# Attention inside a fused encoder layer: zero-padded queries for the scores, transposed probabilities stationary for the values

**Trace summary.** One profiled execution on the slowest core, in us unless ns is written; L12 is line 12 of the kernel. 1 busy time (PEld: TensorE's weight loads), 2 busy tenths in 40 slices (PEclk: granted clock), 3 DMA queues, 4 the chain that ended last, 5 costly groups with the idle time before them and its releaser, 6 DMA issues.

```text
span 4528.4 us, 73429 instructions; the slowest of 8 cores (4511.9 to 4528.4 us)
## 1 busy us (share of the span) xinstructions
PE 4249.4 (94%) x23630; PEld 2037.3 (45%) x24088; DVE 2258.3 (50%) x4199; ACT 1582.0 (35%) x3019; POOL 384.6 (8%) x610
## 2 busy tenths in 40 slices
PE   5899999997999999999999999999999999999897
PEld 2344444443444444444444444444444444444445
DVE  3554544553455554455455455455555555454443
ACT  2334233341333334333233433333333433434221
POOL 1100101010010100101010010101010010100100
PEclk9999999998999999999999999999999999999998
DMA  8687756654353534435353433535353343434546
GB/s 165 133 156 200 170 148 202 163 191 153 129 184 115 188 119 150 156 128 175 124 188 126 171 129 133 179 115 182 135 181 124 131 172 122 173 129 162 163 129 232
DMA packets 121412, 704.77 MB, mean 156 GB/s; under 512 B 13416, under 2 KB 17512, under 8 KB 60904
## 3 DMA queue, kind: packets, MB, share of 16 engines
q1 hardware_dynamic: 107632, 625.33, 39.8%
q0 software_dynamic: 13296, 67.38, 9.2%
q10 hardware_dynamic: 120, 7.34, 0.4%
HBM read 691.31 MB, written 83.39 MB: 171 GB/s over the span
## 4 chain that ended last, share of the span: by engine, by line
PE 87%; issue 4%; DVE 3%; DMA 3%; ACT 3%; another core or an unknown queue 0%; POOL 0%; DVEq 0%; SPq 0%; ACTq 0%; POOLq 0%
PE psd L365 52%; PE psd L372 22%; PE psS L391 4%; PE psO L431 4%; PE psT L410 3%; DMA wring<-wsc 1%; PE psd L380 1%; ACT pr L633 1%; DMA xbuf<-xp 1%; DMA wsc<-wring 1%; ACT junk L600 1%; ACT pT L641 0%; DVE nmx L770 0%; ACT sa L695 0%; DVE xT L744 0%
## 5 line engine op out<-in xcount | busy, mean ns | idle before, releaser
L365 PE MATMUL psd<-xT,wring 128*128 128x512 bf16 (+1 forms) x10589 | 2408.2, 376 | 73.6 <-DVE va L838 22.4
L365 PEld LDWEIGHTS psd<-xT,wring 128*128 128x128 bf16 x10880 | 1002.5, 98 | 1187.4 <-issue 131.7
L372 PE MATMUL psd<-wring,arena 128*128 128x512 bf16 x2814 | 662.0, 380 | 19.0 <-DVE arena L857 7.7
L633 ACT ACTIVATE pr<-psS,nmx 128x640 bf16<-128x640 f32 (+5 forms) x512 | 375.5, 733 | 842.9 <-DVE nmx L770 748.8
L853 DVE SCALAR_TENSOR_TENSOR sa<-sa,psd 128x512 f32<-128x512 f32 (+1 forms) x374 | 251.0, 671 | 559.9 <-ACT sa L695 435.1
L641 ACT ACTIVATE pT<-psT 128x640 bf16<-128x640 bf16 (+4 forms) x512 | 324.9, 635 | 538.6 <-PE psT L410 534.6
L767 DVE TENSOR_TENSOR psS<-psS,bias 128x256 f32<-128x256 f32 (+1 forms) x496 | 209.1, 422 | 434.2 <-PE psS L391 430.4
L695 ACT ACTIVATE sa<-psd 128x512 f32<-128x512 f32 (+1 forms) x374 | 217.6, 582 | 584.3 <-PE psd L365 523.2
L372 PE MATMUL psd<-wring,xT 128*128 128x512 bf16 x1683 | 389.6, 386 | 22.6 <-DMA wring<-wsc 18.4
L372 PEld LDWEIGHTS psd<-wring,arena 128*128 128x128 bf16 x2904 | 261.1, 98 | 317.7 <-issue 31.3
L770 DVE TENSOR_REDUCE nmx<-psS 128x1 f32<-128x640 f32 (+4 forms) x496 | 371.4, 749 | 52.9 <-DVE psS L767 2.3
(11 more groups left out here) (79 smaller groups left out, 2688.1 us busy)
## 6 DMA issues: line engine op xcount, KB each, us to landing
wring<-wsc SPq DMA_DIRECT2D x390, 1024.0 KB, 5.6
wring<-wsc SPq DMA_DIRECT2D x91, 768.0 KB, 4.7
wring<-wt POOLq DMA_DIRECT2D x52, 1024.0 KB, 10.4
xbuf<-xp SPq DMA_DIRECT2D x64, 512.0 KB, 8.1
yp<-xbuf SPq DMA_DIRECT2D x64, 512.0 KB, 6.7
xst<-xp SPq DMA_DIRECT2D x60, 512.0 KB, 8.5
wsc<-wring SPq DMA_DIRECT2D x26, 1024.0 KB, 10.6
wring<-wt POOLq DMA_DIRECT2D x11, 768.0 KB, 9.9
```

Source lines behind the costliest of these rows:

```text
L365: ins = e.matmul(psf[b].ap(0, [[1, g.n]]), lhsT=wu(k0 + kc, c0, 128), rhs=rhs.ap(kc * 512, [[1, g.n]]), start=(kc == 0), stop=(kc == nk - 1))
L372: ins = e.matmul(psf[b].ap(0, [[1, 512]]), lhsT=lhs.ap((k0 + kc) * 512 + sub * 128, [[1, 128]]), rhs=wu(kc, 0, 512), start=(first and kc = ...
L633: e.activation(out=pr[k % 2].ap(c0, [[1, w]]), in_=slot(g.t, k).ap(c0, [[1, w]]), func=AF.Exp, bias=nmx.ap(k % 2, [[1, 1]]), accum_out=rs. ...
```

**Old kernel.**

- time, median of 3 runs (lowest, highest): 4624.23 us (4522.96, 4660.61)
- profiled execution, slowest of 8 cores: 4528.4 us (cores 4511.9 to 4528.4)
- TensorE matmul busy: 4249.4 us, 94% of the span, 23630 instructions
- VectorE / ScalarE busy: 2258.3 us, 50% / 1582.0 us, 35%
- chain that ended last: PE 87%, issue 4%, DVE 3%, DMA 3%, ACT 3%
- TensorE granted clock, mean of core 0: 0.987
- scores L391, 1636 matmuls: 250.9 us busy
- transposes of probabilities L410, 2240 matmuls: 209.1 us busy
- values L431, 2240 matmuls: 220.7 us busy
- VectorE division L789 and reciprocal L786, 528 each: 193.2 us and 84.8 us busy

**Computes.**

```python
# BATCH 32, SEQ 2048, D_MODEL 1024, CHUNK 64, N_HEADS 8, HEAD_DIM 64, BAND_PAST 512, CONV_DIM 512, D_FF 2816
def band_attend(q, k, v, q_pos, k_pos, rel_bias):
    s = jnp.einsum('bqhd,bkhd->bhqk', q.astype(jnp.float32), k.astype(jnp.float32)) * (HEAD_DIM ** -0.5)
    rel = q_pos[:, None] - k_pos[None, :]
    bias = rel_bias[:, jnp.clip(rel, -MAX_REL, MAX_REL) + MAX_REL].astype(jnp.float32)
    qc = q_pos // CHUNK
    kc = k_pos // CHUNK
    allowed = ((k_pos[None, :] >= 0) & (kc[None, :] <= qc[:, None])
               & (kc[None, :] >= qc[:, None] - BAND_CHUNKS))
    s = jnp.where(allowed[None, None], s + bias[None], NEG_INF)
    p = jax.nn.softmax(s, axis=-1)
    return jnp.einsum('bhqk,bkhd->bqhd', p, v.astype(jnp.float32)).astype(v.dtype)

def mixer(xn, conv_prefix, attn_fn, w_in, w_conv, w_conv_out, w_attn_out, w_out):
    proj = xn @ w_in
    ...
    cb, cc, ch, q, k, v, ga, gb = jnp.split(proj, splits, axis=-1)
    cv, conv_state = causal_conv(cc * ch, conv_prefix, w_conv)
    ya = (cb * cv) @ w_conv_out
    ...
    o, new_k, new_v = attn_fn(heads(q), heads(k), heads(v))
    yb = o.reshape(B, L, ATT_DIM) @ w_attn_out
    merged = jax.nn.sigmoid(ga) * ya + jax.nn.sigmoid(gb) * yb
    return merged @ w_out, conv_state, new_k, new_v

def trunk(...):
    ...
        x = x + m
        x = x + swiglu(rmsnorm(x, g_ffn[l]), w_ff1[l], w_ff3[l], w_ff2[l])
    ...
    return rmsnorm(x, g_final), ...
```

**Patch.**

- The query tile `qT` becomes `qz`: for every head a 128-row copy in which the 64 rows of the other head of the pair are zero. The score matmul contracts over all 128 rows of `kT` and writes all 128 query rows. ScalarE writes q in two half-partition copies.
- The first 64 keys are now computed for all 128 queries; VectorE writes the mask value over the unwanted corner of the scores in every unit. One score piece fewer results in tiles that have a past.
- The values matmul takes the transposed probabilities (128x128) as its stationary operand and streams 64 columns of values, so the output stands by queries in `psO`.
- Step N goes from the long sequences. The sums are kept for eight heads, and VectorE divides the whole 128x512 output by them once per 128 queries, into `on`.
- A new step O turns that output with four transposes through `psT`, and ScalarE copies it into `oT`.

```diff
@@ -125,16 +125,20 @@
         return at
     last = len(segs) - 1
     if t < 0:
-        for k in range(35):
+        for k in range(36):
             p = min(last, (k * 27) // 32)
-            at[p] += [(name, k - d) for d, name in enumerate("SNTV") if 0 <= k - d < 32]
+            at[p] += [(name, k - d) for d, name in ((0, "S"), (2, "T"), (3, "V")) if 0 <= k - d < 32]
+            if k >= 4 and (k - 4) % 8 == 7:
+                at[p].append(("O", (k - 4) // 8))
         return at
     if t + 1 < SAMPLE:
         for k in range(32):
             p = (k * 23) // 8
-            for d, name in ((4, "V"), (3, "T"), (1, "N"), (0, "S")):
+            for d, name in ((4, "V"), (3, "T"), (0, "S")):
                 at[p + d].append((name, k))
-        order = {"V": 0, "T": 1, "N": 2, "S": 3}
+            if k % 8 == 7:
+                at[p + 5].append(("O", k // 8))
+        order = {"O": 0, "V": 1, "T": 2, "S": 3}
     else:
         for s, p in enumerate((0, 8, 24, 40)):
             at[p].append(("C", s))
@@ -150,13 +154,12 @@
 
 def score_pieces(g, s):
 
-    cuts = [0, 64, 512 - 128 * s, 512, 640] if g.ti else [512 - 128 * s, 512, 640]
-    cuts = sorted(set(cuts))
+    cuts = sorted({0, 512 - 128 * s, 512, 640} if g.ti else {512 - 128 * s, 512, 640})
     out = []
     for a, b in zip(cuts[:-1], cuts[1:]):
         rel = a - (512 - 128 * s)
         ring = g.half * 512 + rel if rel >= 0 else (1 - g.half) * 512 + 512 + rel
-        out.append((a, b - a, ring, 64 if b <= 64 else 128))
+        out.append((a, b - a, ring))
     return out
 
 
@@ -199,7 +202,7 @@
         junk = sbt("junk", [128, 1024], BF16)
         xT0 = sbt("xT0", [128, 8, 512], BF16)
         xT1 = sbt("xT1", [128, 8, 512], BF16)
-        qT = sbt("qT", [128, 4, 512], BF16)
+        qz = sbt("qz", [128, 4, 2, 512], BF16)
         kT = sbt("kT", [128, 4, 1024], BF16)
         kS = sbt("kS", [128, 4, 256], BF16)
...
@@ -207,6 +210,7 @@
         ubuf = sbt("u", [128, 4, 528], F32)
         zT = sbt("zT", [128, 4, 512], BF16)
         oT = sbt("oT", [128, 4, 512], BF16)
+        on = [sbt(f"on{i}", [128, 512], BF16) for i in range(2)]
         arena_h = es.enter_context(nc.sbuf_tensor("arena", [128, 8192], F32))
         gates = TT(arena_h, [128, 8192])
...
@@ -223,8 +227,8 @@
         keep = sbt("keep", [128, 64], F32)
         half = sbt("half", [128, 1], F32)
         nmx = sbt("nmx", [128, 2], F32)
-        rs = sbt("rs", [128, 2], F32)
-        ri = sbt("ri", [128, 2], F32)
+        rs = sbt("rs", [128, 16], F32)
+        ri = sbt("ri", [128, 16], F32)
         var = sbt("var", [128, 12], F32)
         vae = sbt("vae", [128, 12], F32)
...
@@ -386,24 +393,25 @@
                 open_bank(("S", k % 2 if g.t == 0 else 0), (s_ex, UB[g.t] + k + 1))
                 if g.prompt:
                     s, h = k // 8, k % 8
-                    hp, hc = 64 * (h % 2), h // 2
-                    for (col, w, ring, m) in score_pieces(g, s):
-                        ins = e.matmul(ps.ap(col, [[1, w]], pn=m),
-                                       lhsT=qT.ap(hc * 512 + s * 128, [[1, m]], p0=hp, pn=64),
-                                       rhs=kT.ap(hc * 1024 + ring, [[1, w]], p0=hp, pn=64), start=True, stop=True)
+                    hc = h // 2
+                    for (col, w, ring) in score_pieces(g, s):
+                        ins = e.matmul(ps.ap(col, [[1, w]]), lhsT=qz.ap(h * 512 + s * 128, [[1, 128]]),
+                                       rhs=kT.ap(hc * 1024 + ring, [[1, w]]), start=True, stop=True)
                 else:
                     s, p = k // 4, k % 4
-                    for hp in (0, 64):
-                        q = qT.ap(p * 512 + s * 64, [[1, 64]], p0=hp, pn=64)
-                        e.matmul(ps.ap(0, [[1, 512]], p0=hp, pn=64), lhsT=q,
-                                 rhs=kT.ap(p * 1024 + (s % 2) * 512, [[1, 512]], p0=hp, pn=64), start=True, stop=True)
-                        ins = e.matmul(ps.ap(512, [[1, 64]], p0=hp, pn=64), lhsT=q,
-                                       rhs=kS.ap(p * 256 + s * 64, [[1, 64]], p0=hp, pn=64), start=True, stop=True)
+                    q = qz.ap(p * 1024 + s * 128, [[1, 128]])
+                    e.matmul(ps.ap(0, [[1, 512]]), lhsT=q, rhs=kT.ap(p * 1024 + (s % 2) * 512, [[1, 512]]),
+                             start=True, stop=True)
+                    ins = e.matmul(ps.ap(512, [[1, 64]]), lhsT=q, rhs=kS.ap(p * 256 + s * 64, [[1, 64]]),
+                                   start=True, stop=True)
                 close(ins, "S", g.t, k)
 
             def turn_probabilities(g, k):
                 open_bank("T", (s_pt, UB[g.t] + k + 1))
-                e.wait_ge(s_p, UB[g.t] + k + 1)
+                if g.prompt:
+                    e.wait_ge(s_ex, UB[g.t] + k + 1)
+                else:
+                    e.wait_ge(s_p, k + 1)
                 p = pr[k % 2]
                 if g.prompt:
                     for j in range(0 if g.ti else 4 - k // 8, 5):
@@ -420,16 +428,15 @@
             def values(g, k):
                 if g.prompt:
                     s, h = k // 8, k % 8
-                    hp, hc = 64 * (h % 2), h // 2
                     if h == 0:
-                        open_bank("O", (s_oT, 4 * g.t + s + 1))
+                        open_bank("O", (s_on, 4 * g.t + s + 1))
                     e.wait_ge(s_pt, UB[g.t] + k + 1)
                     js = list(range(0 if g.ti else 4 - s, 5))
                     for j in js:
                         b = s - 4 + j
                         vb = g.half * 4 + b if b >= 0 else (1 - g.half) * 4 + 4 + b
-                        ins = e.matmul(psO.ap(hc * 128, [[1, 128]], p0=hp, pn=64),
-                                       lhsT=va.ap(vb * 512 + h * 64, [[1, 64]]), rhs=pT[k % 2].ap(j * 128, [[1, 128]]),
+                        ins = e.matmul(psO.ap(h * 64, [[1, 64]]), lhsT=pT[k % 2].ap(j * 128, [[1, 128]]),
+                                       rhs=va.ap(vb * 512 + h * 64, [[1, 64]]),
                                        start=(j == js[0]), stop=(j == 4), skip_group_check=True)
                 else:
                     s, p = k // 4, k % 4
@@ -447,6 +454,14 @@
                                    skip_group_check=True)
                 close(ins, "V", g.t, k)
 
+            def turn_outputs(g, s):
+                open_bank("T", (s_oT, 4 * g.t + s + 1))
+                e.wait_ge(s_on, 4 * g.t + s + 1)
+                for hc in range(4):
+                    ins = e.transpose(out=psT.ap(hc * 128, [[1, 128]]), in_=on[s % 2].ap(hc * 128, [[1, 128]]),
+                                      identity=ident.ap(0, [[1, 128]]))
+                close(ins, "O", g.t, s)
+
             def cached_keys(s):
                 e.wait_ge(d_kc, 16 * (s + 1))
...
@@ -469,10 +485,13 @@
                         if not g.prompt and k % 4 == 0:
                             e.wait_ge(d_vc[k // 4], 16)
                         values(g, k)
+                    elif what == "O":
+                        turn_outputs(g, k)
                     elif what == "C":
                         cached_keys(k)
 
             e.wait_ge(s_dset, 1)
+            e.wait_ge(s_zero, 2)
             for t in range(-1, NT):
                 g = geos[t] if t >= 0 else None
...
@@ -630,8 +649,13 @@
                             e.wait_ge(s_pe, PEN["T", g.t, k - 2])
                         c0 = 0 if g.ti or not g.prompt else 512 - 128 * (k // 8)
                         w = (640 if g.prompt else 576) - c0
+                        if g.prompt and k % 8 == 0 and 4 * g.t + k // 8 >= 2:
+                            e.wait_ge(s_ri, 4 * g.t + k // 8 - 1)
+                        if not g.prompt and k == 0:
+                            e.wait_ge(s_ri, 64)
+                        col = k % 16 if g.prompt else k % 2
                         e.activation(out=pr[k % 2].ap(c0, [[1, w]]), in_=slot(g.t, k).ap(c0, [[1, w]]), func=AF.Exp,
-                                     bias=nmx.ap(k % 2, [[1, 1]]), accum_out=rs.ap(k % 2, [[1, 1]])).then_inc(s_ex)
+                                     bias=nmx.ap(k % 2, [[1, 1]]), accum_out=rs.ap(col, [[1, 1]])).then_inc(s_ex)
                     elif what == "T":
                         e.wait_ge(s_pe, PEN["T", g.t, k])
                         if k >= 2:
@@ -645,11 +669,10 @@
                             e.activation(out=pT[k % 2].ap(0, [[1, 512]]), in_=psT.ap(0, [[1, 512]]), func=AF.Copy)
                             e.activation(out=pT[k % 2].ap(512, [[1, 128]], p0=hp, pn=64),
                                          in_=psT.ap(512, [[1, 128]], p0=hp, pn=64), func=AF.Copy).then_inc(s_pt)
-                    elif what == "V" and g.prompt and k % 8 == 7:
-                        s = k // 8
-                        e.wait_ge(s_pe, PEN["V", g.t, k])
-                        e.activation(out=oT.ap(s * 128, [[512, 4], [1, 128]]), in_=psO.ap(0, [[128, 4], [1, 128]]),
-                                     func=AF.Copy).then_inc(s_oT)
```

(53 more changed lines are left out.)

**Outcome.**

| | before | after |
|---|---|---|
| median of 5 runs (lowest, highest), us | 4525.4 (4522.96, 4660.61) | 4366.2 (4329.47, 4646.38) |
| profiled execution, span, us | 4528.4 | 4327.9 |
| matmul busy / idle of the span, us | 4249.4 / 279.0 | 4010.9 / 317.0 |
| TensorE waits that have a named releaser, us | 222.1 | 305.8 |

The ratio is 0.96, 95% interval [0.9529, 0.9671], over the fast runs; in the two slowest runs of the changed kernel, 4447.3 and 4646.4 us, one die was granted a clock of 0.89 to 0.95 and the other 0.98. The core spans of the profiled run lie between 4318.4 and 4327.9 us. The forecast of 4310 us lay 18 us under the profiled span.

The account below looks back on a forecast made before the run. TensorE time per attention unit was taken to bound the kernel: 0.49 us x 512 units = 250 us gained, less 16 us of transposes and 15 us of waits, net 219 us off 4528, about 4310 us, range 4235 to 4425.

Parts of the forecast that it names:

- Step 1: Whole kernel: TensorE, busy 94% of the span, sets the time; the normalisation taken from VectorE (193 us) gains nothing.
- Step 2: TensorE, scores and values: the four crossings into and out of the 64-wide shapes go, 0.38 us per attention unit.
- Step 3: TensorE, scores and values: the dropped score piece gives 0.05 us per unit, the shorter value stream 0.06.
- Step 4: Added work: 64 groups of four transposes, 16 us; waits for the shared transpose bank and new memset, perhaps 15 us.
- The way to a slower kernel: Crossings stay, memset lengthens the score chain (58 us), output turns hold the transpose bank (96 us): 4680 us; over 2% slower 0.03.

**Why the prediction was right in its result, and where its terms were off.**

**The main cause.** The kernel became 4.4% faster in the profiled execution (4528.4 to 4327.9 us) because TensorE no longer uses half of its array for scores and values. Each change of the array's form between two neighbouring matmuls cost about 0.1 us beyond the columns: on entering a half-array group, on leaving it, and once inside the scores, where a piece of 64 rows and 64 columns stood before pieces of 64 rows and 128 columns. Together these are 0.55 us (0.10 into the scores, 0.22 inside and out of them, 0.10 into the values, 0.13 inside and out of them) of the 0.68 us that a full unit, one with all its past keys, gained. Two runs show it by halves. With the values' stationary widened from 64 to 128 columns and the stream left as it was, the kernel took 4433.8 us, 94.6 less. With full-size scores alone it took 4428.9 us, 99.5 less.

The other 0.13 us of a unit is the shorter stream of the values, 64 columns instead of 128: their group takes 0.27 us to the projections with full-size weights and 128 columns, and 0.14 in the changed kernel. Neither of the two runs has it, and neither has the output turns. So it is partly chance that their gains add up to 194 us, close to the whole difference of 200.5: what they lack is one gain of some 50 us (0.13 us on 384 full units, an estimate) and the costs of the output turns.

The weights of a half-array group were not loaded ahead: its first load starts only with its first matmul, and in the widened run the loads' idle time of this kind fell from 233.5 to 48.9 us. Whether that late load costs the time, or is only the sign of a change of form that does, no run separates.

The Trainium skill, "TensorEngine Tiling (Array Packing)", Key Properties, says that a switch of the tiling mode drains TensorE. The traces agree as far as they show a cost at every change: eight projections are followed by half-width values 1.83 us after their start and by full-width ones 1.73 us after, and the score piece of 64 rows and 64 columns takes 0.14 us to the next of another form where its columns take 0.03. The Trainium skill, "TensorE: Matmul & The Clock Gate", Step-by-step, has weight loads pulled ahead of running matmuls where row groups do not conflict or a background buffer takes them. The trace agrees for full-size groups: the values' first load starts 0.22 us before their first matmul in the changed kernel, and together with it in the kernel before.

**Step 1, TensorE bounds the kernel, and VectorE's relief is worth nothing: right for the kernel before.** The division and reciprocals taken from the kernel before, matmuls untouched, left VectorE with 245 us less work and the time at 0.9988 of before [0.9961, 1.0016]. After the change TensorE waits more for VectorE (151.8 us instead of 77.9), and whether the relief is worth something there was not tested.

**Step 2, the four crossings of a unit (into and out of the scores and the values) cost 0.38 us and go: right.** The two entries were read at 0.10 us each and 0.10 us each is what went; the two ways out, put at 0.09, measure 0.10. There was a fifth crossing that the prediction did not see, inside the scores.

**Step 3, the rest of a unit, 0.11 us (one score piece 0.05, shorter value stream 0.06): too small, and the scores' part for a wrong reason.** The whole gain of a full unit was 0.68 us, not 0.49. Scores to projections fell from 0.49 to 0.27 us: 0.22, where 0.09 for leaving and 0.05 for the piece were forecast. The prediction put 0.13 us of the scores down to the number of pieces, and took 0.05 of it as won. In the kernel before, groups of three pieces take as long as groups of four (0.49 to 0.50), and the time sits in one place: 0.11 us behind the piece of 64 rows and 64 columns, which the next piece follows in another form. All of it went. With the dropped piece put back at full size, four pieces take 0.27 us and the kernel 4334.1 us, 6 more than without, which is less than the changed kernel's own executions differ.

For the values 0.15 us was forecast (0.09 for leaving, 0.06 for the stream) and 0.26 came: 0.40 to 0.27 with wider weights alone, then 0.27 to 0.14 with the shorter stream. The prediction priced the 64-column stream too dearly; five such matmuls take 0.14 us, 0.028 each, half of the 0.056 that 128 columns take. The prediction took 0.053 for these from 0.28 over 5, which is 0.056; the slip is worth under 0.02 us a unit.

The Trainium skill, "TensorE: Matmul & The Clock Gate", Back-to-back issue gap, gives about 60 cycles for any matmul of up to 64 columns. The trace is close to it, with 0.028 us (67 cycles of 2.4 GHz) for 64 columns; no run here goes below 64.

The sum also gave every one of the 512 units the full gain. 128 of them stand in tiles without a past, have one to four matmuls for the values instead of five, and never had the piece of 64 rows and 64 columns. By itself that made the sum some 10 us too large (an estimate, 0.05 and half of 0.06 on 128 units); the larger error the other way covered it.

**Step 4, what is added costs 31 us (16 of output transposes, 15 of waits): right in the transposes, much too small in the waits.** Four output transposes take 0.22 us to the next group, 14 us for the 64 of them. The waits were put at 15 us, and grew by 84 (222.1 to 305.8 us with a named releaser). Span less these waits and less 14 us fell from 4306 to 4008 us: 298 us gained, where 250 were forecast, and 98 given back, where 31 were. The two misses have opposite signs, so the net of 219 us forecast and 200.5 measured agree better than their parts. That the forecast came within 18 us is in part luck.

A part that nobody forecast is in the clock. The mean granted clock fell on every core, from between 0.987 and 0.990 to between 0.982 and 0.984. Over the spans that is some 52 us of clock not granted before and 73 us after, an estimate from these means and an upper bound of what it cost, as idle time is in it. So up to 20 us of the gain may have gone there.

**Where the waits come from.** In the changed kernel TensorE waits 66.5 us for the division of the whole output block before the output transposes, 31 times 2.1 us, and 9.6 us on the copy of their bank. The place of these transposes looks like the cause, but moving them gained nothing. Moved two segments later, their wait on the division fell to 0.9 us, but waits of values on the copies of probabilities rose from 21.9 to 53.0 us and of scores on the exponential from 7.6 to 36.1, and the kernel took 4335.0 us against 4327.9. With the division moved behind the next score maximum as well it took 4316.1 us, and those two waits still came to 77 us. With full-size scores alone, where there is no output transpose at all, the waits rose by 54 us. So the output turns are not what most of the waiting hangs on: a TensorE that is done sooner runs into the softmax chain of VectorE and ScalarE, which has one score buffer. How much of this is the pace of TensorE and how much the mask write that the chain got with it (0.11 us a unit) is not shown. The timeline of the run with the division moved too shows one such place, where an exponential held back by VectorE's other work stands in ScalarE's queue ahead of the copy that TensorE needs. Which part of that chain would have to be shortened was not tried.

**The way to a slower kernel** needed the crossings to stay and the memset and the output turns to cost 154 us. The crossings went. The memset takes 43.0 us on VectorE (112 ns each) and scores waited 7.6 us for their buffer, less than the 14.3 of before. The output turns were feared to cost 96 us by holding the transpose bank. The waits in front of them come to 76 us, but 66.5 of these are for the division and only 9.6 for the bank.

**What to carry to other kernels.**

Read the cost of a small matmul from start to start of its neighbours, not from busy time or the count of columns: a group that takes 0.40 us where its columns take 0.27 and whose first weight load starts only with its first matmul pays for a change of the array's form. Look for such changes inside a group as well. Between full-size matmuls a zero-padded or wider operand can be cheaper than a smaller one, as here, where multiplying by zeros in the scores, with one piece fewer, saved some 100 us. After such a gain look for the next chain: with the output turns moved, 66 us of waits went in one place and 60 came back in two others, so price added waits by the chain that runs beside the matmuls and not by the instruction that shows them.

**What the runs showed of the hardware that was not expected.**

After a wait of 2.29 us in the run with the output turns moved, TensorE was granted half of its clock, the 1.2 GHz level, for more than two microseconds; stretches of that trace, with the granted clock before the DMA share:

```profile
1352.20:1354.10 1.90, 1.89 (x11) 0.69 (x8) 1.61 (x4) 0.00 (x0) 0.00 (x0) 1.00 0.00 0
1356.70:1358.70 2.00, 2.00 (x8) 0.90 (x8) 0.53 (x1) 0.60 (x1) 0.00 (x0) 0.50 0.98 360
1358.70:1360.20 1.50, 1.50 (x5) 0.56 (x4) 0.00 (x0) 0.00 (x0) 0.00 (x0) 0.57 0.26 109
1360.20:1362.50 2.30, 2.25 (x17) 1.29 (x17) 1.17 (x3) 1.19 (x2) 0.00 (x0) 1.00 0.00 0
```

A projection then took 0.43 us instead of 0.216, and eight of them with the next group behind them 3.21 us (1356.99 to 1360.20) instead of 1.73. In the changed kernel a wait of 2.56 us at another place was followed by a full clock:

```profile
1951.77 0.38 PE L461 MATMUL psT<-ident,on 128*128 128x128 bf16 x4 [2.56 <-DVE on L827]
...
1951.70:1954.00 2.30, 2.23 (x15) 1.15 (x15) 1.21 (x3) 2.21 (x6) 1.13 (x4) 1.00 0.00 0
```

The run with the output turns moved also has a second wait of 2.29 us, in front of the values at 1869.12 us, and the granted clock behind it (1869.1 to 1872 us) is 1.00. So a stall of this size can cost another 1.5 us in slow matmuls, or nothing, and these traces do not tell what decides it.
